# Conv sums turned by the DMA in two pairs, taps placed ahead of three merges, the norm's shift made on GpSimd

### Which function is being tuned?

```python
def conv_module(c_in, conv_w, conv_b, ln_g, ln_b, w_conv_out):
    a, b = jnp.split(c_in, 2, axis=-1)          # 512 channels each
    u = a * jax.nn.sigmoid(b)
    u_pad = jnp.pad(u, ((0, 0), (CONV_WIDTH - 1, 0), (0, 0)))
    y = lax.conv_general_dilated(u_pad, conv_w[:, None, :], ...,
                                 feature_group_count=D_CONV) + conv_b   # 31 taps, depthwise
    y = jax.nn.silu(layernorm(y, ln_g, ln_b))
    return y @ w_conv_out

merged = gates[:, :, 0] * y_ret + gates[:, :, 1] * y_pool + gates[:, :, 2] * y_conv
x = x + merged @ w_out[l]
```

### What was edited?

The second pair of channel blocks is now split, turned and copied out as the first is, through the same planes (split_y, turn_y, y_out with a pair number), and the four TensorE transposes go. The sums of both pairs lie in y_tokens, so statistics and normalising take 512 elements at once. On VectorE all remaining taps stand behind the first retention merge, ahead of the other three merges and a subtraction; the merges come in another order; a subtraction for the conv gate stands behind the statistics. The shift is the product of a negated mean (VectorE) and the factor, on GpSimd. ScalarE's list changes to fit. The diff, without the declarations of two semaphores:

```diff
--- before.py
+++ after.py
@@ -147,10 +147,10 @@
         head_meansq = sb("head_meansq", [P, T, HEADS])
         head_meansq_eps = sb("head_meansq_eps", [P, T, HEADS])
         head_rs = sb("head_rs", [P, T, HEADS])
-        ln_stats = sb("ln_stats", [P, T, 2, 6])
+        ln_stats = sb("ln_stats", [P, T, 6])
         ln_mean_var = sb("ln_mean_var", [P, T, 2])
-        ln_small = sb("ln_small", [P, 3, T])
-        ln_var, ln_rstd, ln_shift = (ln_small[:, i, :] for i in range(3))
+        ln_small = sb("ln_small", [P, 4, T])
+        ln_var, ln_rstd, ln_shift, ln_minus = (ln_small[:, i, :] for i in range(4))
 
 
 
@@ -231,7 +231,7 @@
         mT_whole = pin
         weighted = gates
         ysilu = v
-        y_front = g_silu[:, :, 0:256]
+        y_tokens = g_silu
 
         acc = ctx.enter_context(nc.psum_tensor("acc", [P, T, 2, NB], F32))
         tr = ctx.enter_context(nc.psum_tensor("tr", [P, 2, NB], F32))
@@ -529,14 +530,10 @@
                 mm.then_inc(tr_full, 1)
 
             def turn_merged(l):
+                if l == 0:
+                    pe.wait_ge(ident_landed, 16)
                 pe.wait_ge(merged_all, l * 4 + 1)
                 transpose4(("m", l), [merged[:, 0, 0, i * P:(i + 1) * P] for i in range(4)])
-
-            def turn_y_back(l):
-                if l == 0:
-                    pe.wait_ge(ident_landed, 16)
-                pe.wait_ge(conv_step, (l + 1) * CH * TAPS)
-                transpose4(("y", l), [y[:, c, tokens(t)] for t in range(T) for c in (2, 3)])
 
             def hT(k, t):
                 return hT_hi[:, k, tokens(t)], hT_lo[:, k, tokens(t)]
@@ -678,7 +675,7 @@
                     pe.wait_ge(ret_lo_ready, l * T + t + 1)
                     wide(l, M_RET, M_RET, t, side, range(4), True, True)
                 in_block(l, M_GATE_CONV, 0)
-                in_block(l, M_GATE_CONV, 1, mid={4: lambda: turn_y_back(l)})
+                in_block(l, M_GATE_CONV, 1)
                 in_block(l, M_GATE_CONV + 1, 0)
                 in_block(l, M_GATE_CONV + 1, 1)
                 pe.wait_ge(conv_lo_ready, l * T + 1)
@@ -749,8 +746,10 @@
                                        ret_planes[:, c].rearrange("p a h n -> p (a h n)")
                                        ).then_inc(merged_turned[c], 16)
 
-            def turn_y_front(l):
-                sp.wait_ge(y_split, (l + 1) * T)
+            def turn_y(l, pair):
+                at = 2 * l + pair
+                sp.wait_ge(y_split, (at + 1) * T)
+                sp.wait_ge(y_whole, at)
                 sp.dma_start_transpose(yT_planes[:].rearrange("p a (g n) -> p (a g) n", n=P),
                                        y_planes[:].rearrange("p a k n -> p (a k n)")
                                        ).then_inc(y_turned, 16)
@@ -806,7 +805,9 @@
                     if hf % 2 == 0 and f * FFN2 <= g < f * FFN2 + FB:
                         turn_h(l, f, g - f * FFN2)
                 if hf % HALVES == 2 * M_GATE_POOL + 2 + RAWS:
-                    turn_y_front(l)
+                    turn_y(l, 0)
+                if hf % HALVES == 2 * M_RET + RAWS:
+                    turn_y(l, 1)
                 for t in range(T):
                     if hf % HALVES == 2 * M_B + t + RAWS:
                         turn_u(l, t)
@@ -1052,32 +1053,29 @@
                                          accum_out=head_sumsq[:, t, hd:hd + 1]
                                          ).then_inc(head_sumsq_ready, 1)
 
-            def split_y_front(l, t):
-                act.wait_ge(conv_step, l * CH * TAPS + 2 * TAPS)
+            def split_y(l, pair, t):
+                act.wait_ge(conv_step, l * CH * TAPS + 2 * (pair + 1) * TAPS)
+                act.wait_ge(y_turned, 16 * (2 * l + pair))
                 nc.scalar.copy(y_planes[:, :, 2 * t:2 * t + 2, :],
-                               y[:, 0:2, tokens(t)].bitcast(U16)
+                               y[:, 2 * pair:2 * pair + 2, tokens(t)].bitcast(U16)
                                .rearrange("p c (n a) -> p a c n", a=2)).then_inc(y_split, 1)
 
-            def y_front_out(l):
-                act.wait_ge(y_turned, 16 * (l + 1))
+            def y_out(l, pair):
+                act.wait_ge(y_turned, 16 * (2 * l + pair + 1))
                 act.wait_ge(ret_ready, (l + 1) * T)
-                nc.scalar.copy(y_front.bitcast(U16).rearrange("p t (n a) -> p a t n", a=2),
+                nc.scalar.copy(y_tokens[:, :, 256 * pair:256 * pair + 256].bitcast(U16)
+                               .rearrange("p t (n a) -> p a t n", a=2),
                                yT_planes[:].rearrange("p a (t n) -> p a t n", t=T)
-                               ).then_inc(y_front_whole, 1)
+                               ).then_inc(y_whole, 1)
 
             def ln_apply(l, t):
-                name = ("y", l)
                 act.wait_ge(ln_shift_ready, l + 1)
-                for n, src in enumerate((y_front[:, t, :], bank(name)[:, t * 256:t * 256 + 256])):
-                    a = nc.scalar.activation(pin[:, t, n * 256:n * 256 + 256], src, ACT.Identity,
-                                             bias=ln_shift[:, t:t + 1], scale=ln_rstd[:, t:t + 1])
-                a.then_inc(tr_taken[TURN[name] % 2] if t else yn_ready, 1)
+                nc.scalar.activation(pin[:, t, :], y_tokens[:, t, :], ACT.Identity,
+                                     bias=ln_shift[:, t:t + 1], scale=ln_rstd[:, t:t + 1]
+                                     ).then_inc(yn_ready, 1)
 
             def split_yn(l, t):
-                if t:
-                    wait_tr_taken(act, ("y", l))
-                else:
-                    act.wait_ge(yn_ready, l + 1)
+                act.wait_ge(yn_ready, l * T + t + 1)
                 nc.scalar.copy(ret_planes[:, t],
                                pin[:, t, :].bitcast(U16).rearrange("p (h n a) -> p a h n",
                                                                    h=CH, a=2)
@@ -1174,8 +1172,8 @@
 
                 cast(ahead(M_GATE_POOL + 1))
                 gate_tanh(l, POOLED, 0, 1)
-                split_y_front(l, 0)
-                split_y_front(l, 1)
+                split_y(l, 0, 0)
+                split_y(l, 0, 1)
                 head_squares(l, 0)
                 head_squares(l, 1)
                 cast(ahead(M_GATE_POOL + 1) + 1)
@@ -1201,23 +1199,25 @@
 
                 cast(ahead(M_RET))
                 gate_tanh(l, RET, 1, 1)
-                y_front_out(l)
+                y_out(l, 0)
                 cast(ahead(M_RET) + 1)
 
                 cast(ahead(M_GATE_CONV))
+                split_y(l, 1, 0)
+                split_y(l, 1, 1)
+                y_out(l, 1)
                 cast(ahead(M_GATE_CONV) + 1)
-                cast(ahead(M_GATE_CONV + 1))
                 ln_apply(l, 0)
                 split_yn(l, 0)
                 ln_apply(l, 1)
                 split_yn(l, 1)
-                gate_tanh(l, CONV, 0, 0)
-                gate_tanh(l, CONV, 0, 1)
-
+                cast(ahead(M_GATE_CONV + 1))
                 conv_silu(l, 0)
                 conv_high(l, 0)
+                gate_tanh(l, CONV, 0, 0)
                 conv_silu(l, 1)
                 conv_high(l, 1)
+                gate_tanh(l, CONV, 0, 1)
                 gate_tanh(l, CONV, 1, 0)
                 cast(ahead(M_GATE_CONV + 1) + 1)
                 gate_tanh(l, CONV, 1, 1)
@@ -1602,7 +1602,7 @@
                 if br == RET:
                     wait_acc_taken(dve, l, M_POOL, t, n)
                 else:
-                    dve.wait_ge(merged_ret, l * 4 + 2 * t + n + 1)
+                    dve.wait_ge(merged_ret, l * 4 + 2 * n + t + 1)
                 m = merged[:, t, n, :]
                 nc.vector.tensor_tensor(m, m, gt, ALU.add).then_inc(done_sem, 1)
 
@@ -1625,21 +1625,13 @@
                     xT_hi[s].bitcast(F32), ALU.mult, ALU.subtract
                 ).then_inc(tr_taken[TURN[("m", l)] % 2] if t == c == 0 else merged_lo_ready, 1)
 
-            def ln_stat_front(l, t):
-                dve.wait_ge(y_front_whole, l + 1)
-                nc.vector.bn_stats(ln_stats[:, t, 0, :], y_front[:, t, :]
-                                   ).then_inc(ln_stats_ready, 1)
-
             def ln_stat(l, t):
-                name = ("y", l)
-                wait_tr_full(dve, name)
-                nc.vector.bn_stats(ln_stats[:, t, 1, :], bank(name)[:, t * 256:t * 256 + 256]
-                                   ).then_inc(ln_stats_ready, 1)
+                dve.wait_ge(y_whole, 2 * (l + 1))
+                nc.vector.bn_stats(ln_stats[:, t, :], y_tokens[:, t, :]).then_inc(ln_stats_ready, 1)
 
             def ln_mean(l, t):
-                dve.wait_ge(ln_stats_ready, l * 2 * T + T + t + 1)
-                nc.vector.bn_aggr(ln_mean_var[:, t, :],
-                                  ln_stats[:, t, :, :].rearrange("p a n -> p (a n)")
+                dve.wait_ge(ln_stats_ready, l * T + t + 1)
+                nc.vector.bn_aggr(ln_mean_var[:, t, :], ln_stats[:, t, :]
```

(36 more changed lines are left out.)

### Where does the old version spend its time?

The page is one execution under the profiler, slowest core; times in us unless marked ns, Lnnn a source line. Parts: engine busy times, 40 slices in busy tenths (PEclk is TensorE's granted clock), DMA queues, the critical chain, the costliest instruction groups (busy, mean ns, idle before and its releaser), DMA issues.

```text
span 1122.5 us, 13054 instructions
## 1 busy us (share of the span) xinstructions
PE 1115.9 (99%) x4997; PEld 923.7 (82%) x4997; DVE 802.8 (72%) x992; ACT 654.6 (58%) x750; POOL 37.7 (3%) x67
## 2 busy tenths in 40 slices
PE   9999999999999999999999999999999999999998
PEld 7888888888888888888888888888888888888886
DVE  6856566899999875655476655378999987665553
ACT  6765446664658765554475554376637577656441
POOL 0100000000200000000000000000002001000000
PEclk9999999999999999999999999999999999999999
DMA  9985665773866786666497666467738667866551
GB/s 367 313 277 197 228 236 180 255 215 125 258 223 194 211 284 216 206 204 225 143 309 240 210 201 228 170 218 249 199 122 281 234 197 231 267 215 225 159 187 38
DMA packets 131822, 245.18 MB, mean 218 GB/s; under 512 B 101024, under 2 KB 101408, under 8 KB 107184
## 3 DMA queue, kind: packets, MB, share of 16 engines
q1 hardware_dynamic: 129408, 237.53, 63.7%
q0 software_dynamic: 1648, 6.06, 1.4%
q10 hardware_dynamic: 704, 0.75, 0.2%
HBM read 219.16 MB, written 1.05 MB: 196 GB/s over the span
## 4 chain that ended last, share of the span: by engine, by line
PE 97%; ACT 1%; DMA 1%; DVE 1%; issue 0%; POOL 0%; POOLq 0%; ACTq 0%; DVEq 0%
PE acc L434 31%; PE acc L435 31%; PE acc L436 31%; PE acc L478 1%; PE acc L483 1%; PE acc L487 1%; DMA retT_planes<-ret_planes 1%; PE ret L701 0%; ACT w_hi L840 0%; PE tr L621 0%; ACT v L1089 0%; ACT ret_planes L1081 0%; ACT pin L1072 0%; PE tr L613 0%; PE ret L633 0%
## 5 line engine op out<-in xcount | busy, mean ns | idle before, releaser
L1290 DVE TENSOR_TENSOR w_lo<-raw,w_hi 128x2048 fp32r<-128x2048 f32 (+2 forms) x204 | 445.6, 2213 | 85.4 <-ACT w_hi L840 85.3
L840 ACT CAST w_hi<-raw 128x2048 fp32r<-128x2048 f32 (+2 forms) x204 | 375.4, 1849 | 215.6 <-PE acc L436 202.4
L434 PE MATMUL acc<-w_hi,xT_hi 128*128 128x512 f32 x1152 | 450.6, 391 | 0.0
L436 PE MATMUL acc<-w_hi,xT_lo 128*128 128x512 f32 x1152 | 448.5, 389 | 0.0
L435 PE MATMUL acc<-w_lo,xT_hi 128*128 128x512 f32 x1152 | 448.2, 389 | 0.0
L436 PEld LDWEIGHTS acc<-w_hi,xT_lo 128*128 128x128 f32 x1152 | 216.2, 188 | 45.2
L434 PEld LDWEIGHTS acc<-w_hi,xT_hi 128*128 128x128 f32 x1152 | 216.3, 188 | 44.9 <-DVE gates L1599 0.4
L435 PEld LDWEIGHTS acc<-w_lo,xT_hi 128*128 128x128 f32 x1152 | 216.3, 188 | 44.1
L1373 DVE SCALAR_TENSOR_TENSOR h<-acc,rs,silu_gate 128x256 f32<-128x256 f32 x88 | 42.5, 483 | 152.1 <-ACT silu_gate L907 152.1
L434 PE MATMUL acc<-w_hi,hT_hi 128*128 128x512 f32 x348 | 135.4, 389 | 0.0
L435 PE MATMUL acc<-w_lo,hT_hi 128*128 128x512 f32 x348 | 135.4, 389 | 0.0
(11 more groups left out here) (150 smaller groups left out, 657.5 us busy)
## 6 DMA issues: line engine op xcount, KB each, us to landing
raw<-in_weights SPq DMA_DIRECT2D x192, 1024.0 KB, 5.2
raw<-in_weights SPq DMA_DIRECT2D x8, 512.0 KB, 3.5
raw<-in_weights SPq DMA_DIRECT2D x12, 256.0 KB, 7.6
bias<-in_gate_bias POOLq DMA_DIRECT2D x6, 512.0 KB, 6.9
first<-in_first SPq DMA_DIRECT2D x7, 384.0 KB, 5.9
x<-in_x SPq DMA_DIRECT2D x2, 512.0 KB, 12.3
scale_row<-in_pool_scale POOLq DMA_DIRECT2D x2, 512.0 KB, 7.1
hT_planes<-h_planes SPq DMA_TRANSPOSE x54, 3.1
```

Of the source, the lines that this page charges most:

```text
L434: nc.tensor.matmul(o, a_hi, b_hi, start=first, stop=False)
L436: return nc.tensor.matmul(o, a_lo, b_hi, start=False, stop=last)
L840: nc.scalar.copy(w_hi[:, hf % HIGHS, 0:n], raw[:, hf % RAWS, 0:n]).then_inc(hi_split, 1)
L1290: nc.vector.tensor_tensor(w_lo[:, hf % RAWS, 0:n], raw[:, hf % RAWS, 0:n], w_hi[:, hf % HIGHS, 0:n].bitcast(F32), ALU.subtract).then_inc(l ...
```

### What were the times without the change?

| what | value |
|---|---|
| profiled execution, its time | 1124.31 us |
| its span | 1122.5 us |
| TensorE busy | 1115.9 us (99%) |
| VectorE, ScalarE, GpSimd busy | 802.8, 654.6, 37.7 us |
| granted clock of TensorE, mean | 0.999 |
| statistics of the layer norm, layer 0, first to last | 335.58 to 337.64 us |
| GpSimd's power for the norm, layer 0 | starts 337.73, takes 0.72 us |
| first normalising pass on ScalarE, layer 0 | starts 338.81 us |

### Faster or slower?

Change in run time: +0.14%.

The changed kernel takes 1126.7 us (median of 22 runs, 1125.9 to 1127.82) against 1124.91 us before (22 runs in the same sessions, 1124.41 to 1127.07). The ratio is 1.0014, with a 95% interval of 1.0007 to 1.002: slower by 0.14%, inside the 0.2% that counts as no change, but with an interval clear of 1. The forecast was 1123.0 us, with a range of 1122.3 to 1124.8.

What follows compares the result with a forecast made beforehand. TensorE, busy 99% of the span, was taken to bound the kernel. Two layers times 0.44 us (transposes) plus 0.4 us (wait), with a few hundredths for bank release, made 1.8 us off 1124.8: 1123.0 us, range 1122.3 to 1124.8.

Steps and rivals of the forecast that it cites:

- Removing the four TensorE transposes: On TensorE's stream, the transposes of the conv sums between matmuls: their removal was to save 0.44 us in each layer.
- The bank released earlier: An earlier bank release was to add a few hundredths of a us to the saving.
- the sums were to be whole near 333.5: Conv sums ahead of the norm: after taps, casts, split, a 3.1 us DMA turn and 1.35 us copy out, whole near 333.5.
- The subtraction behind the statistics: On VectorE: it would end near 337.7, TensorE needing it near 339.0, so about 1.3 us to spare.
- some 1.5 more: GpSimd's part of the norm after statistics of about 1.9 us; normalising would start near 337 instead of 338.8.
- the 0.4 us wait before the conv product: TensorE's wait for its left operand, about 0.4 us a layer, would go: operand ready near 346.1, wanted near 347.1.
- the 1.8 us that was forecast: Total saving over both layers: 2 x (0.44 + 0.4) plus a few hundredths, of 1124.8 us.
- The way to slower that was named: Turn queued behind a weight load, 4 us late; TensorE stalls 2.7 us a layer, about 1129 us; slower by over 0.2%: 0.10.

### Why was the prediction wrong?

The main cause of the outcome: the change put a subtraction directly behind the layer norm's statistics on VectorE. It reads two inputs from SBUF, and while it ran, GpSimd's power (the -1/2 power that makes the norm's factor) did not get through: it took 2.76 us, and 0.72 before. So the norm came late, and TensorE waited longer before the conv product (0.83 us for 0.40) and again in the output product (0.48 for 0.04), in each layer. With VectorE made to wait until the norm's shift was ready, and nothing else changed, the power took 0.72 us again, these gaps fell to 0.1 us or less, and the kernel took 1124.35 us instead of 1126.7. That kernel lost about 1.0 us elsewhere and gained 0.7 at its start and behind its last matmul, so the 2.35 us are a balance; what the held power cost is read from the four gaps, 2.5 us together.

Point by point:

- Removing the four TensorE transposes was priced at 0.44 us a layer and gave 0.45. The bank released earlier gave 0.06. Right.
- With the last taps ahead of three merges, and the turn of the sums by the DMA and their copy out behind them, the sums were to be whole near 333.5; the statistics began at 334.01, in a kernel whose TensorE ran 0.5 us later from the start. Right.
- The subtraction behind the statistics was to end near 337.7 with 1.3 us to spare for TensorE. It ended at 338.19, and TensorE took it without a gap. Right, and beside the point: its own deadline was checked, and not what it does to the engine beside it.
- GpSimd's part was put at "some 1.5 more" after the statistics, so that normalising would start near 337. This step failed. GpSimd's part took 3.1 us, from 336.01 to 339.1, because the power waited for the subtraction. The 0.72 us behind that estimate was read at a place where a gate piece, with one input in PSUM, ran beside the power, and the change put another kind of instruction there.
- From this, the 0.4 us wait before the conv product was to vanish. It grew to 0.83 us. Counted from its own start, TensorE came 0.5 us earlier and the norm did not; and the normalised sums' first join (VectorE's copy of turned 16-bit planes back into whole words), a subtraction and the second join stood ahead of the operand's low part. With the subtraction put ahead of the first join and a gate piece between the two, the power still held, the gap was 0.48 us in layer 0 and 0.69 in layer 1, and the time 1124.97 us.
- A term was missing: the gap of 0.48 us in the output product, where VectorE, late from its idle time before the join, delivered a weight half's low part late. It went when VectorE waited for the shift (0.1 us) and also when its order was changed.
- A second term was missing: 0.49 us in layer 1, where an 8 KB packet of VectorE's instructions fell into a turn of x by the DMA and made it 3.7 us instead of 3.0. The change altered the number of VectorE's instructions and so the packet's place. With eight idle memsets on VectorE the packet lay 5.3 us earlier, the gap was gone and the kernel took 1125.5 us; with eight copies on ScalarE the packet and the gap stayed and it took 1126.71.

The sum per layer is then -0.45 - 0.06 + 0.43 + 0.45, about +0.37 us where -0.9 was forecast; with 0.49 at the turn, 0.33 behind the last matmul and a start 0.53 us later, this is the 2.1 us of the spans. The 0.33 is a late addition of VectorE; it was there in the four kernels whose last instruction packet came 1.4 to 1.7 us after the last matmul's start and not in the other four, but nothing was run to test it alone. The start is a matter of the single execution as far as was seen. With VectorE's wait for the shift and the memsets together the kernel took 1123.79 us, inside the forecast's range and 1.3 us under the kernel before, with an interval that just touches no change. So most of the 1.8 us that was forecast seems to have been there, for a kernel with two edits more.

The way to slower that was named, a turn that queues behind a weight load and lands 4 us late, did not happen: the sums' turn was issued at 329.55 and the copy out began at 332.62, 3.1 us later.

### What carries over to other kernels?

Where a small GpSimd operation lies on the path, look at what VectorE does beside it: put an operation there that didn't hold GpSimd here (a gate piece, with one input in PSUM), or let VectorE wait for the microsecond, since a big one with both inputs in SBUF held GpSimd for all its length, and so did a copy with one. A duration read in one neighbourhood doesn't hold in another. When an engine's list changes, walk the lists of its neighbours to the next point where TensorE waits, and not only to the deadline of what was moved; and where TensorE is busy 99% of the span, half a microsecond either way can come from where an instruction packet falls.

### What did the runs show of the hardware?

- GpSimd's power on two columns takes 0.72 us alone or beside a gate piece (one input in PSUM), and 2.69 to 2.76 us when it starts 0.1 to 0.2 us after a VectorE subtraction of 2.2 us with both inputs in SBUF.
- A run of twelve taps, back to back with two SBUF inputs each, held a GpSimd multiplication on eight columns for 4.79 us, though it started before eleven of them; an addition of the same size beside a gate piece took 0.20. A 16-bit copy with one SBUF input held a GpSimd operation too (0.66 us for 0.19).
- An 8 KB instruction packet that began 1.2 to 1.8 us after the issue of a DMA turn of 3.0 to 3.1 us made it 3.5 to 3.7 us long; one that began within 0.9 us of the issue left it at 3.0 to 3.1. In the changed kernel's packet records the turn's packets, 20 ns each at first, averaged 143 ns in the quarter of a microsecond from 942.35, just after the packet's start at 941.9.
